# A trunk layer in fp32 on eight cores: query units alternated with first u halves, the gate chain moved behind them, and one root taken by exp and ln

**Profile.** The page is one execution under the profiler, slowest core; times in us unless marked ns, Lnnn a source line. Parts: engine busy times, 40 slices in busy tenths (PEclk is TensorE's granted clock), DMA queues, the critical chain, the costliest instruction groups (busy, mean ns, idle before and its releaser), DMA issues.

```text
span 1108.7 us, 12605 instructions; the slowest of 8 cores (1096.9 to 1108.7 us)
## 1 busy us (share of the span) xinstructions
PE 908.1 (82%) x4292; PEld 561.5 (51%) x4292; DVE 620.3 (56%) x608; ACT 376.6 (34%) x401; POOL 231.6 (21%) x217
## 2 busy tenths in 40 slices
PE   3499896877899798899999687889999889876665
PEld 0266572554666684466777344455555555521211
DVE  0223245897467762847655876888877777600003
ACT  0223223331211302323233533577777666500000
POOL 0000011022112220211000450434555444410000
PEclk9999899988899899888899887799999998999998
DMA  8999959399699989665188976399999999999993
GB/s 268 336 325 338 347 186 321 108 318 320 228 320 328 349 302 310 195 204 202 58 276 315 287 239 227 137 337 340 343 338 342 332 336 343 342 335 345 344 334 135
DMA packets 60414, 315.72 MB, mean 285 GB/s; under 512 B 7217, under 2 KB 7865, under 8 KB 36015
## 3 DMA queue, kind: packets, MB, share of 16 engines
q1 hardware_dynamic: 41919, 247.79, 65.9%
q0 software_dynamic: 18432, 67.12, 18.1%
HBM read 314.26 MB, written 0.57 MB: 284 GB/s over the span
## 4 chain that ended last, share of the span: by engine, by line
PE 46%; DMA 28%; DVE 13%; issue 5%; ACT 4%; POOL 1%; SPq 0%; DVEq 0%; POOLq 0%; ACTq 0%
PE ps L1889 15%; DMA ring<-stream 12%; DMA wada<-ada 7%; DVE ring_lo L1359 6%; DMA raw<-z_w 4%; DMA dve_w<-ada 3%; PE ps L1508 3%; PE ps L1543 3%; DVE dve_acc L1136 3%; ACT s_hi L939 3%; PE ps L1517 2%; PE ps L1873 2%; PE ps L1506 2%; PE ps L1542 2%; PE ps L1618 1%
## 5 line engine op out<-in xcount | busy, mean ns | idle before, releaser
L1359 DVE TENSOR_TENSOR ring_lo<-ring,s_hi 128x2048 fp32r<-128x2048 f32 (+1 forms) x107 | 258.0, 2439 | 66.8 <-ACT s_hi L939 66.8
L939 ACT ACTIVATE s_hi<-ring 128x2048 fp32r<-128x2048 f32 (+1 forms) x107 | 197.6, 1862 | 92.9 <-PE ps L1889 81.3
L1889 PE MATMUL ps<-s_hi,x_st 128*128 128x512 f32 (+1 forms) x352 | 144.0, 415 | 32.0 <-DVE ring_lo L1359 31.8
L1889 PE MATMUL ps<-ring_lo,x_st 128*64 128x512 f32 (+1 forms) x352 | 138.6, 404 | 0.0
L1136 DVE SCALAR_TENSOR_TENSOR dve_acc<-dve_w,cT_s,dve_acc 128x1024 f32<-128x1024 f32 x90 | 115.3, 1281 | 21.6 <-DMA dve_w<-ada 17.0
L639 POOL DMA_DIRECT2D dve_w<-ada x96 | 51.3, 535 | 352.1 <-DVE dve_acc L1136 197.1
L1993 PE MATMUL ps<-ring,h_all 128*64 128x512 f32 x352 | 85.3, 610 | 36.6 <-DMA ring<-stream 35.4
L1042 DVE TENSOR_TENSOR w_lo<-raw,w_hi 128x1024 fp32r<-128x1024 f32 x22 | 26.9, 1224 | 146.7 <-ACT w_hi L724 146.7
L1889 PEld LDWEIGHTS ps<-s_hi,x_st 128*128 128x128 f32 (+1 forms) x352 | 59.1, 168 | 79.7 <-issue 53.2
L1405 DVE TENSOR_TENSOR down_sb<-ps,gate 128x512 f32<-128x512 f32 x2 | 1.4, 691 | 130.9 <-PE ps L1993 130.9
L1993 PEld LDWEIGHTS ps<-ring,h_all 128*64 128x64 f32 x352 | 25.1, 138 | 94.6 <-issue 94.4
(11 more groups left out here) (281 smaller groups left out, 1671.5 us busy)
## 6 DMA issues: line engine op xcount, KB each, us to landing
ring<-stream SPq DMA_DIRECT2D x148, 1024.0 KB, 17.0
dve_w<-ada POOLq DMA_DIRECT2D x96, 512.0 KB, 7.3
wada<-ada SPq DMA_DIRECT2D x32, 1024.0 KB, 13.8
raw<-z_w SPq DMA_DIRECT2D x56, 512.0 KB, 7.6
late_w<-ada POOLq DMA_DIRECT2D x32, 512.0 KB, 5.2
wv<-w_v SPq DMA_DIRECT2D x16, 512.0 KB, 5.2
xT_s<-xT SPq DMA_DIRECT2D x4, 1536.0 KB, 18.5
xnat_s<-xnat SPq DMA_DIRECT2D x16, 384.0 KB, 7.2
```

What stands on the lines that cost most here:

```text
L939: nc.scalar.activation(s_hi[:, n % HI, cols], ring[SLOT_OF[n]][:, cols], ACT.Copy).then_inc(s_hi_ready, 1)
L1359: nc.vector.tensor_tensor(ring_lo[SLOT_OF[n]][:, cols], ring[SLOT_OF[n]][:, cols], s_hi[:, n % HI, cols].bitcast(F32), ALU.subtract).then_ ...
L1889: mm = nc.tensor.matmul(dst[0:rows, :], lhs, w[:, cols], start=first and p == 0, stop=last and p == len(stationary) - 1)
```

**Timings so far.**

| what | value |
|---|---|
| median of 3 runs | 1124.23 us (1123.88 to 1127.14) |
| the profiled execution | 1110.29 us, span 1108.7 us |
| TensorE (PE) busy | 908.1 us, 82% |
| VectorE (DVE) busy | 620.3 us, 56% |
| ScalarE (ACT) busy | 376.6 us, 34% |
| DMA | 315.72 MB, mean 285 GB/s |
| granted TensorE clock of the cores | 0.931 to 0.943 |

**Reference program.**

```python
def token_mixer(h, hc, ...):
    z = h @ w_in                      # latent tokens, 512
    zc = hc @ w_in                    # context tokens, 256
    qn, qr = mla_queries(z, g_q, w_uq)            # rms_norm(z[..., :512]) @ w_uq
    kn, kr, v = mla_keys_values(z, g_kv, w_ukv)   # rms_norm(z[..., 512:768]) @ w_ukv
    ...
    mq, mk, mv, o, gt = mlstm_project(z, conv_w, conv_b, w_mq, w_mk, b_gate)
    ...
def rms_norm(x, g):
    return x * lax.rsqrt(jnp.mean(x * x, axis=-1, keepdims=True) + EPS) * g
def mlstm_project(z, ...):
    u = silu(dwconv_centred(z[..., OFF_U:OFF_V], conv_w, conv_b))   # 1024 columns
    gates = z[..., OFF_G:] + b_gate   # 16 columns: input and forget, two directions
def mlstm_chunkwise(...):             # lf = log_sigmoid(fg), cumulative sums, running maxima
    ...
def reference(x, c, ...):             # adaLN: mod = silu(c) @ w_ada + b_ada, six rows of 2048
    x = layer_norm(ALPHA * x + mod[2] * y, ...)
    x = layer_norm(ALPHA * x + mod[5] * conv_ffn(modulate(x, mod, 3), ...), ...)
```

**Change tried.** The list becomes q, q, u three times over (chunks 1 to 3 of q, with the halves of u 1 and the first half of u 2 between them), then the narrow units stand ahead of each remaining u unit, with three of them behind the last. The gate chain's bias and log-sigmoid move to the first u unit and its steps to the units behind it. The root of the compressed keys' norm is exp(-0.5 ln(x)) on ScalarE, and VectorE's reciprocal of the whole tile goes; the key norm now comes ahead of the query norm. The adaLN tiles are dealt out anew over the first units, and the four slots of the early adaLN weights are used in reverse order, so that two later tiles may be fetched from the first slot freed. Context lines are cut to the nearest ones.

```diff
@@ -84,12 +84,15 @@
 UNITS = [("early", j, 0) for j in range(7)] + [("q", 0, 0), ("q", 0, 1), ("early", 7, 0)]
-UNITS += [("q", c, h) for c in range(1, QK) for h in range(2)]
+for c in range(1, QK):
+    UNITS += [("q", c, 0), ("q", c, 1), _u[c - 1]]
+_u = _u[QK - 1:]
 _m = 0
     _n = (_i + 1) * 23 // len(_u) if _i + 1 < len(_u) else len(_own)
-    UNITS += [_unit] + _own[_m:_n]
+    UNITS += _own[_m:_n - 3 if _i + 1 == len(_u) else _n] + [_unit]
     _m = _n
+UNITS += _own[-3:]
 NU = len(UNITS)
@@ -144,10 +147,10 @@
 DVE_ADA = {}
-_first = {EARLY1: 5, EARLY1 + 1: 1, EARLY1 + 2: 1, EARLY1 + 3: 1, EARLY1 + 4: 1, EARLY1 + 5: 1, EARLY1 + 6: 1, U1: 3}
+_first = {EARLY1: 4, EARLY1 + 1: 2, EARLY1 + 2: 1, U1: 3, U1 + 1: 1, U1 + 2: 1, U1 + 3: 3}
 _share = {("u", 0): 5.2, ("u", 1): 4.3}
 _fixed = IN_STREAM * KT - sum(_first.values())
-_weight = [_share.get((u[0], u[2]), 0.6) if n > U1 else 0.0 for n, u in enumerate(UNITS)]
+_weight = [_share.get((u[0], u[2]), 0.6) if n > U1 + 3 else 0.0 for n, u in enumerate(UNITS)]
 _weight = [_first.get(n, w * _fixed / sum(_weight)) for n, w in enumerate(_weight)]
@@ -489,7 +492,7 @@
                         sp.wait_ge(ada_used, 4 * (j - 1) + s + 1)
-                    sp.dma_start(wada[:, s], io["ada01"][j, s].rearrange("p (k m) -> p k m", m=512)).then_inc(ada_in[s], 16)
+                    sp.dma_start(wada[:, 3 - s], io["ada01"][j, s].rearrange("p (k m) -> p k m", m=512)).then_inc(ada_in[s], 16)
                 if j in XT_BESIDE:
@@ -631,7 +634,7 @@
                 if m == 1:
-                    pool.wait_ge(ada_used, 32)
+                    pool.wait_ge(ada_used, 29)
                 elif m == 3:
@@ -744,7 +747,7 @@
                 if c == 1:
-                    act.wait_ge(normed, 2)
+                    act.wait_ge(normed, 1)
                 elif c == 2:
@@ -773,11 +776,12 @@
                     nc.scalar.activation(sq_kv[1][:], zkv[:, 1, :], ACT.Square).then_inc(z_kept, 1)
-                elif n == U1:
+                elif n == U1 + 1:
                     act.wait_ge(sum_ready, 1)
-                    nc.scalar.activation(rms_kv[:], ps[:, 4:6, :].rearrange("p a b -> p (a b)")[:, 0:TOK], ACT.Sqrt,
-                                         bias=eps[:], scale=1.0 / KV_LORA).then_inc(root_ready, 1)
+                    own_chain.after(nc.scalar.activation(rms_kv[:], ps[:, 4:6, :].rearrange("p a b -> p (a b)")[:, 0:TOK],
+                                                         ACT.Ln, bias=eps[:], scale=1.0 / KV_LORA))
+                    nc.scalar.activation(rms_kv[:], rms_kv[:], ACT.Exp, scale=-0.5).then_inc(root_ready, 1)
                 if n == O_TURN[0] + 1:
@@ -796,7 +800,7 @@
                 elif (kind, c, half) == ("o", 0, 0):
-                    act.wait_ge(normed, 1)
+                    act.wait_ge(normed, 2)
                     act.wait_ge(sum_ready, 1)
@@ -810,14 +814,14 @@
                     begin_conv(c)
-                if n == EARLY1 + 4:
+                if n == U1:
                     nc.scalar.activation(soft[:], soft[:], ACT.Ln, bias=1.0).then_inc(soft_ready, 1)
-                elif n == U1 + 1:
+                elif n == U1 + 4:
                     act.wait_ge(gates_ready, 1)
@@ -1127,7 +1131,7 @@
                     elif i == 1:
-                        dve.wait_ge(normed, 2)
+                        dve.wait_ge(normed, 1)
                     else:
@@ -1142,7 +1146,6 @@
                 dve.wait_ge(root_ready, r + 1)
-                own_chain.after(nc.vector.reciprocal(rms[:], rms[:]))
                 for k in range(n):
@@ -1186,16 +1189,15 @@
                     tiles = []
-                elif n == U1:
-                    dve.wait_ge(root_ready, 1)
+                elif (kind, c, half) == ("o", 0, 0):
+                    dve.wait_ge(root_ready, 2)
                     nc.vector.reciprocal(stat[0:NT, 42:43], stat[0:NT, 41:42]).then_inc(normed, 1)
-                elif n in SPLIT_AHEAD:
+                if n in SPLIT_AHEAD:
                     add_tiles(tiles[:2])
                     tiles = tiles[2:]
-                if n in SPLIT_AHEAD:
                     lo_part(SPLIT_AHEAD[n])
-                if n == U1:
-                    norm(1, zkv, KVK, V_GKV, rms_kv, TOK)
+                if n == U1 + 2:
+                    norm(0, zkv, KVK, V_GKV, rms_kv, TOK)
                 add_tiles(tiles)
@@ -1206,7 +1208,7 @@
                     nc.vector.tensor_tensor(kl, kl, kr_tmp[:], ALU.add).then_inc(kr_ready, 1)
-                elif n == EARLY1 + 3:
+                if n == U1:
                     dve.wait_ge(gate_in, 64)
@@ -1229,14 +1231,14 @@
                     convolve(c)
-                if n > EARLY1 + 4:
-                    while step < min(8, 3 * (n - EARLY1 - 4)):
+                if n > U1:
+                    while step < min(8, 3 * (n - U1)):
                         gate_step(step)
                     nc.vector.tensor_copy(gcol[:].rearrange("p b c -> p (b c)"), ps[:, 6, 0:16 * LB]).then_inc(cols_kept, 1)
-                if (kind, c, half) == ("u", 3, 0):
+                if (kind, c, half) == ("u", 3, 1):
                     dve.wait_ge(tok_done, 1)
@@ -1514,7 +1516,7 @@
                     for k in range(4):
-                        mm = nc.tensor.matmul(ps[32 * k:32 * k + 32, 6, :], cpad[:, 4 * s + k, :], wada[:, s, k, :],
+                        mm = nc.tensor.matmul(ps[32 * k:32 * k + 32, 6, :], cpad[:, 4 * s + k, :], wada[:, 3 - s, k, :],
                                               start=(s == 0), stop=(s == 3))
@@ -1554,7 +1556,7 @@
                 elif m == 0:
-                    pe.wait_ge(root_ready, 2)
+                    pe.wait_ge(root_ready, 1)
                 raw_wait(n)
@@ -1657,7 +1659,7 @@
                                      stop=True).then_inc(kr_swapped, 1)
-                elif (kind, c, half) == ("q", QK - 1, 1):
+                elif n == U1:
                     pe.wait_ge(z_kept, 2 + KVK)
@@ -1673,9 +1675,10 @@
                     turn_own(O_BANK[b])
-                if (kind, c, half) == ("u", 2, 0):
+                if (kind, c, half) == ("u", 2, 1):
                     pe.wait_ge(erow_exp, 1)
+                    pe.wait_ge(narrow_kept, Q_NAT)
                     for b in range(LB):
@@ -1683,7 +1686,7 @@
                     mm.then_inc(cols_turned, 1)
-                elif (kind, c, half) == ("u", 2, 1):
+                elif (kind, c, half) == ("u", 3, 0):
```

**Estimate beforehand.** DMA was taken to limit the stage, leaving only its 20 us idle hole to gain from: 16 us earlier at the third u unit, less 4 kept back, passes 12 us to the end, giving 1112 us, 8 in 10 between 1104 and 1122.

**Effect.** The edit cost 2.0% of the run time.

The changed kernel took 1144.41 us (median of 4 runs, 1137.04 to 1144.78) against 1124.06 us for the kernel before: a ratio of 1.0197, 95% interval 1.0164 to 1.0231. It is slower by 2%, where 1112 us had been forecast.

What follows compares the result with a forecast made beforehand.

Steps and rivals of the forecast that it cites:

- the rival: Changed stage's loop, posed after the result: u weights sharing one raw slot slow every turn; no single wait matters; no chance given.
- The premise that the stage is limited by DMA: Stage of the change: DMA share 0.99 at 337 GB/s, same bytes, so it shortens only where DMA idles.
- the hole at the gates: 190 to 220 us, before the change: DMA leaves 20 us unused while VectorE is busy 24.9 of 30 us.
- The log-sigmoid 5 us earlier: Start of the gate chain on ScalarE, at 190.28 us before: expected some 5 us earlier.
- The strongest way to a slower kernel: ScalarE's wait for first u weights and last u unit behind two more ropes; if both come last, about 1130 us.
- The reciprocal's 4.96 us gone against 1 us of ScalarE: VectorE's gate chain: reciprocal of 4.96 us goes, for about 1 us more of ScalarE.
- The third u unit's low part 16 us earlier: Behind the gate chain: low part starts near 211 us, not 227.52, with about the same bytes moved.
- 12 us pass to the end: After the stage: of 16 us, 4 are kept back; 12 reach the end because later stages wait for this one.
- The two more ropes ahead of the last u unit: End of the stage's unit list: ropes moved ahead of the last u unit, counted as zero.
- The earlier fetch of two adaLN tiles: Early adaLN slots: fetching two tiles earlier, counted as zero.

**Why the prediction was wrong.**

**Main cause.** 1112 us had been forecast, 12 us less than the kernel before; the changed kernel took 1144 us, 20 us more. The change reorders a list of units, and some waits are addressed by places in that list. The new order put three groups of them on the path: the store and the copy of the gates and the query norm's reciprocal near the first half of u 2, the row sums of the adaLN tiles in the middle, and the weights of the last u unit, held behind three ropes with three slots. Moving these alone, with the new order kept but for two ropes put back behind the last u unit, brought the kernel from 1.0197 times the kernel before to 0.9942 (0.9914 to 0.9969), 29 us; this is the repaired kernel below. Each group alone brought 13 us (tail: 1.0077), 10 us (gates and query norm: 1.0108, an interval that overlaps the changed kernel's) and 11 us (sums: 1.0098), each known to 5 us at best. The even spacing of the u units by three, the rival, was kept up to the thirteenth of fourteen u units in all of them, so it did not make the loss. Part of the sums' 11 us may be a gain open to the old order as well: TensorE had waited 12.4 us at them before, and the old order was not run with its sums moved.

**The premise that the stage is limited by DMA and can gain only what is idle in it** fits the traces, though no run tests it by itself: bytes and busy times did not move, the idle share did. But the hole at the gates, 20 us before, was to give up 12 to 16 us and left 15.3 us on the slowest core after, and new holes of 7.4 and 11.2 us opened behind it. The forecast put VectorE's 24.9 us of work in that hole down to the gate chain with the reciprocal in it. By the trace of the kernel before the chain's own steps are about 9.7 us of it and the norm with its reciprocal 7.0; the rest is adaLN tiles, 6.4, and two low parts, 2.5.

**The log-sigmoid 5 us earlier: wrong, it came 4.9 us later** (192.6 us for 187.7, median of the cores). The first u unit did move up, by four places (16 to 12) and not the three of the forecast. But ScalarE now splits its weights ahead of copying the keys out, and they land after the keys are ready:

```profile
174.07 1.06 ACT L727 ACTIVATE w_hi<-raw 128x1024 fp32r<-128x1024 f32 x1 [16.05 <-DMA raw<-z_w]
175.03 0.37 ACT L739 ACTIVATE krg<-ps 128x256 f32<-128x256 f32 x1
```

The key copies begin at 173.4 us, not 165.0 (medians), with everything of the gates behind them. Of these 8.4 us some 5 are this wait with the split itself; the rest is TensorE's product for the keys, which ends at 168.3 us, not 164.9. The fetch queue stands behind the copies too, as it stores the gate columns from them: the weights of place 13 are issued at 177.1 us, not 168.7. The strongest way to a slower kernel that the forecast named had this wait in it, with no price of its own. The Trainium skill, page "PSUM — Partial Sum Buffer", section "Engine vs sequencer instructions", states that "ScalarE/VectorE/GpSimdE queues are strict FIFO"; by that rule a copy that is ready stands behind a split that is not, and the trace agrees: 16.05 us idle, and for the last 6 of them TensorE's product was done (at 168.1 us on this core) and the copies were ready behind the split.

**The reciprocal's 4.96 us gone against 1 us of ScalarE: right.** With this alone put into the kernel before, the gates end 4.1 us earlier and the kernel takes 0.9931 of its time (0.9901 to 0.9961). The new exp cost 0.84 us and no table load: the only one, 1.28 us, stands ahead of the ln, and the square root had needed one there too. The Trainium skill, page "ScalarE: Activation LUTs", section "Table sets: the hidden batching unit", says that ln followed by exp takes one load, since one set holds both; the trace agrees.

**The third u unit's low part 16 us earlier: right in kind, 10.4 us in size** (214.6 us for 225.0). As a measure of time won it was wrong: the unit stands three places earlier in the list, with three units and five adaLN tiles fewer ahead of it, 0.5 MB each. At the 337 GB/s of the DMA-limited stretch these eight transfers are about 12 us (an estimate), still to be done behind it.

**12 us pass to the end: this step failed.** The forecast took 16 us of lead at the third u unit, let the DMA's limit eat 4, and passed the other 12 to the kernel's end. It did not ask how much work the new order had moved behind that point, nor which waits stand at places of the list that it shifts. At the fifth u unit the lead was 0.1 us; there the fetch queue had waited 19.8 us for the gates and VectorE 12.35 us for a transposition that TensorE makes two units later. At the next stage's start a lag of 29 us stood in its place (456.4 us for 427.0).

**The two more ropes ahead of the last u unit, counted as zero: wrong by 13 us.** The forecast's way to a slower kernel named this wait, with ScalarE's, and priced both at 1130 us; the kernel took 1144, and the other two groups of waits were not in that price.

**The earlier fetch of two adaLN tiles, counted as zero: nothing shows against it.** With the early adaLN slots and these fetches as before, the changed kernel took 1.0213 times the kernel before (1.0168 to 1.0258), where it had 1.0197.

**Even with the waits moved, the alternation itself gained nothing that can be seen.** The repaired kernel, with the new root in it, has 0.9942, and the kernel before with the new root alone 0.9931; their intervals overlap. Where both lists have done the same work, the low parts begin at the same time: at the second half of u 5 at 327.7 us in the repaired kernel and at 328.0 with the root alone, at the two halves of u 6 at 340.3 and 340.6, 356.4 and 356.7 (medians, on two chips whose kernels before differ by 0.9%, 3 us here). Against the kernel before, the repaired one leads by 12 us at the first half of u 5, which stands one place earlier than it did, by 4 us at the second half, at its old place, and lags by 4 us at the first half of u 7, one place later than it was. Two things work against a gain. The DMA still idles 12.4 us between 200 and 230 us behind VectorE's gate chain. And TensorE waits 34.2 us for low parts of u weights, against 9.4 us with the root alone (medians, from 190 us to the next stage). Whether the even spacing, with one raw slot for nearly all u units, makes these waits was not tried and stays open.

**What to carry to other kernels.**

When a list of units is reordered, write beside each wait that is addressed by an index where its producer stands in the old list and in the new; a wait whose producer has moved behind it, or a fetch queue that meets one earlier, can cost more than the reordering gives. With k slots, put at most k - 1 other units between two whose weights must be prepared ahead; here, with three slots, three other units cost 13 us against one. Compare two orders where both have done the same work: a lead at a unit that merely moved up the list is not time won, and one that is must be followed to the stage's end.

**What the runs showed of the hardware that was not expected.**

A DMA share near 1 does not fix the rate. In the kernel before the engines' share was 0.99 at 337 GB/s from 340 to 360 us, and 0.99 at 307 GB/s from 160 to 170 us; in the changed kernel it was near 1 with still less moved:

```profile
180.00:190.00 10.00, 10.00 (x51) 8.12 (x51) 9.58 (x11) 1.79 (x2) 2.11 (x4) 0.94 0.98 282
190.00:200.00 10.00, 10.00 (x46) 6.72 (x45) 5.17 (x7) 5.69 (x5) 1.67 (x3) 1.00 0.97 290
```

Time without DMA work, worked out from the share, may thus understate what such a stretch could still move; what held the rate down there was not tried. The granted clock of TensorE moved with the waits: the median over the cores of its mean was 0.937 before, 0.922 after and 0.932 with the waits moved. TensorE's busy time on the slowest core differed by only 2.5 us between the first two, so the clock explains little of the loss.
